# Moving the issue of 182 expert weight pieces from SyncE's queue to GpSimd's queue

## The chip, the cores and the metric

The kernel runs on one core of a Trainium2 chip. The core has TensorE (PE in the rows; its weight loads are PEld), VectorE (DVE), ScalarE (ACT), GpSimd (POOL), SyncE (SP), 16 DMA engines, an on-chip memory of 128 partitions, and the matmuls' result memory of 8 banks (`ps`). The metric is the device time of one execution in microseconds. An engine's instructions run in the order in which they are written; the engines meet through semaphores, and a DMA is issued by an engine and adds 16 to a semaphore when its data has landed. A DMA issued by SyncE goes by the hardware queue; one issued by GpSimd goes by the queue whose descriptors GpSimd's software writes.

## What is computed

One decoder layer on 256 tokens of 1024 float32 numbers: two attention mixers in parallel, their gated sum, and then a mixture of 32 experts, of which each token takes 4. The experts are the larger part:

```
logits = xt @ w_router + b_router
top_val, top_idx = lax.top_k(logits, TOP_K)          # 4 of 32
probs = softmax(top_val)
def expert_block(xb, e):
    g = minimum(xb @ w_gate[e] + b_gate[e], 7.0)
    u = clip(xb @ w_up[e] + b_up[e], -7.0, 7.0)
    a = g * sigmoid(1.702 * g) * (u + 1.0)
    return a @ w_down[e] + b_down[e]                 # times its probability, added to the token's row
x = x + moe(rmsnorm(x)); return rmsnorm(x)
```

Each expert has three matrices of 1024 x 1024 float32 numbers. All 32 experts' weights are read from device memory whatever the routing, 403 MB in total.

## The kernel before

The program is written engine by engine (`block.sync`, `block.gpsimd`, `block.scalar` and so on), with every wait written out by hand. It has two stages. The first, up to about 222 us of the span, does projections, attention, output projection, residual, norm and routing. The second does the 32 experts.

**Pieces.** A weight matrix is loaded as two pieces of 2 MiB: `expert_v[m][e, j]` is 128 partitions times 4 rows of 1024 numbers, so each partition gets one run of 16 KiB. There are 6 pieces to an expert (`PIECES`) and 192 in all, numbered n in the order in which TensorE uses them; the table `ORDER` names expert, matrix and half of each. They go through a ring of 10 buffers (`RING = 10`); piece n lies in `ring[n % 10]`. The buffers are spread over memory that earlier parts used and so bear different names in the rows: `pool` (seven of them), `attn`, `slot_wv` and `slot_gt`.

**Users.** `product` on TensorE runs twice 8 matmuls of 512 columns on each piece (L1044), in two halves of the array, and the last one adds 1 to `pieces_used`. Before a piece it waits at L1036 for the semaphore of the ring slot, `ld_ring[n % 10]`, to reach the count that the helper `landed` gives. `five` runs five experts; it is written out once for the first five and then stands in a hardware loop of 5 turns; `last_pair` does experts 30 and 31 together, with the last piece loaded as three DMAs (`ld_last`), of 1 MiB and twice 512 KiB. Between the products TensorE picks the next expert's tokens (L980), turns them (L700), adds the biases (L1028) and adds the outputs of the experts before (L1063).

**Issuers.** SyncE issues the first ten pieces at L369 as their buffers come free in the first stage, then four small loads of `b_down` (L420) behind a wait for the routing weights, and then the 182 pieces from n = 10 on (L422 to L428), each behind `pieces_used >= n - 9`, that is when TensorE has used the piece that lay in the buffer before. Behind them stand the load of the last norm's gain `g_fin` into the buffer `slot_gt` (L431, 512 KiB, behind `pieces_used >= 189`), a loop for experts with over 64 tokens, which has no turn with these inputs, and the four stores of the output (L446).

**GpSimd** computes six reciprocal roots of the norms, each one `pow` on a column (L456) behind a wait for `var_ready`: two at the start, two behind the residual, two at the end. It does nothing else.

## Time and profile before

| | us |
|---|---|
| median of 3 runs | 1140.3 |
| lowest and highest of them | 1139.89 and 1141.5 |
| the profiled execution's own time | 1140.3 |
| its span, first to last instruction | 1138.4 |
| TensorE busy | 1090.7 |
| VectorE busy | 307.0 |
| ScalarE busy | 215.5 |
| GpSimd busy | 3.6 |
| packets of SyncE's queue, share of 16 DMA engines | 92.2% |

The profiled execution took the median's time, and 1.9 us of it lie around the span. Matmuls are pipelined and their ends are modelled, so that a TensorE busy for 96% of the span need not be what sets its end. GpSimd's and SyncE's DMA issues are not counted as busy. TensorE's granted clock was at its upper level, 2.4 GHz, in all 40 slices.

### The profile page before, as it was taken

To read this page: it belongs to the slowest core of one execution; us is meant where nothing else is said; L and a number is where in the kernel's file an instruction comes from. 1 tells how busy PE (TensorE), PEld (TensorE's weight loads), DVE (VectorE), ACT (ScalarE), POOL (GpSimd) and SP (SyncE) were. 2 spreads that over 40 slices of the span, in tenths; PEclk is the share of its full clock that TensorE was granted. 3 is DMA by queue.
4 is the path that set the end of the run, shared out by engine and by line. 5 is a ranking of instruction groups with operands and counts; after the bars stand their busy time and mean duration, and the time that the engine had idled before them with its cause. 6 is when DMAs were issued, how large, how long until landed. Compare 5 with 4: busy or idle time off the path is not lost.

```text
span 1138.4 us, 12258 instructions
## 1 busy us (share of the span) xinstructions
PE 1090.7 (96%) x5261; PEld 500.2 (44%) x5261; DVE 307.0 (27%) x689; ACT 215.5 (19%) x371; POOL 3.6 (0%) x11
## 2 busy tenths in 40 slices
PE   7999999999999999999999999999999999999997
PEld 6888889733343333333333333333333333333332
DVE  8566778411111111111111111111111111111122
ACT  5444656211111111111111111111111111111002
POOL 0000000000000000000000000000000000000000
PEclk9999999999999999999999999999999999999999
DMA  9854229999999999999999999999999999999995
GB/s 352 268 182 152 112 81 409 398 398 429 427 429 427 428 428 427 428 427 429 427 429 428 429 428 429 428 428 429 428 428 428 428 428 429 428 429 428 428 428 239
DMA packets 44841, 439.24 MB, mean 386 GB/s; under 512 B 3947, under 2 KB 5507, under 8 KB 20229
## 3 DMA queue, kind: packets, MB, share of 16 engines
q1 hardware_dynamic: 44788, 438.74, 92.2%
q8 instruction: 24, 0.39, 0.1%
q14 instruction: 13, 0.10, 0.0%
q10 hardware_dynamic: 16, 0.00, 0.0%
HBM read 437.68 MB, written 1.05 MB: 385 GB/s over the span
## 4 chain that ended last, share of the span: by engine, by line
PE 79%; DMA 15%; DVE 2%; ACT 1%; issue 1%; POOL 0%; DVEq 0%; ACTq 0%; POOLq 0%
PE ps L1044 48%; DMA pool<-in_w_up_dram 11%; PE ps L1063 5%; PE ps L700 5%; DMA pool<-in_w_down_dram 4%; PE ps L980 4%; PE ps L730 2%; PE ps L780 2%; PE ps L738 2%; PE ps L1028 2%; ACT o_t L634 1%; PE ps L833 1%; PE ps L834 1%; PE ps L835 1%; DVE w_lo L1225 1%
## 5 line engine op out<-in xcount | busy, mean ns | idle before, releaser
L1044 PE MATMUL ps<-pool,o_t 128*64 128x512 f32 x2144 | 481.3, 595 | 20.5 <-ACT o_t L634 12.8
L1044 PEld LDWEIGHTS ps<-pool,o_t 128*64 128x64 f32 x2144 | 150.3, 137 | 309.1 <-issue 282.1
L1496 DVE TENSOR_SCALAR v_tok<-ps 128x512 f32<-128x512 f32 x32 | 22.1, 692 | 504.3 <-PE ps L1044 504.3
L634 ACT ACTIVATE o_t<-ps 128x512 f32<-128x512 f32 x32 | 19.1, 597 | 315.8 <-PE ps L700 315.7
L641 ACT ACTIVATE attn<-ps 64x512 f32<-64x512 f32 x60 | 35.5, 592 | 217.7 <-PE ps L1044 217.0
L1044 PE MATMUL ps<-slot_wv,o_t 128*64 128x512 f32 x304 | 69.4, 598 | 4.4 <-issue 4.4
L1044 PE MATMUL ps<-slot_gt,o_t 128*64 128x512 f32 x304 | 69.4, 598 | 4.2 <-ACT o_t L634 4.1
L1044 PE MATMUL ps<-attn,o_t 128*64 128x512 f32 x320 | 72.2, 592 | 0.4 <-DMA attn<-in_w_up_dram 0.4
L1063 PE MATMUL ps<-attn,o_t 128*128 128x512 f32 (+1 forms) x152 | 71.6, 600 | 0.8 <-DVE attn L1569 0.8
L621 ACT ACTIVATE attn<-v_tok 128x512 f32<-128x512 f32 x32 | 20.2, 630 | 228.0 <-DVE v_tok L1496 228.0
L980 PE MATMUL ps<-xs,work 128*64 128x512 f32 x256 | 60.7, 593 | 0.0
L700 PEld LDWEIGHTS ps<-cst,work 128*128 128x128 f32 (+1 forms) x268 | 33.1, 173 | 44.2 <-issue 41.5
L1502 DVE TENSOR_SCALAR a_rows<-ps 128x512 f32<-128x512 f32 x32 | 22.1, 692 | 107.4 <-PE ps L1044 107.4
L700 PE MATMUL ps<-cst,work 128*128 128x128 f32 (+1 forms) x268 | 47.4, 296 | 1.0 <-DVE work L1315 1.0
L1044 PEld LDWEIGHTS ps<-attn,o_t 128*64 128x64 f32 x320 | 23.5, 137 | 45.8 <-issue 43.3
L1044 PEld LDWEIGHTS ps<-slot_wv,o_t 128*64 128x64 f32 x304 | 21.4, 136 | 40.0 <-issue 40.0
L1044 PEld LDWEIGHTS ps<-slot_gt,o_t 128*64 128x64 f32 x304 | 20.3, 136 | 40.7 <-issue 35.3
L833 PE MATMUL ps<-h_hi,w_hi 128*128 128x256 f32 x128 | 37.9, 296 | 0.0
L1063 PEld LDWEIGHTS ps<-attn,o_t 128*128 128x128 f32 (+1 forms) x152 | 26.5, 190 | 25.4 <-issue 22.4
L834 PE MATMUL ps<-h_lo,w_hi 128*128 128x256 f32 x128 | 36.1, 282 | 0.0
L835 PE MATMUL ps<-h_hi,w_lo 128*128 128x256 f32 x128 | 36.1, 282 | 0.0
L1456 DVE CAST pick_bias<-cst 128x128 fp32r<-128x128 f32 x32 | 7.3, 228 | 97.8 <-PE ps L1044 97.8
(195 smaller groups left out, 960.3 us busy)
## 6 DMA issues: line engine op xcount, KB each, us to landing
pool<-in_w_gate_dram SPq DMA_DIRECT2D x45, 2048.0 KB, 29.9
pool<-in_w_up_dram SPq DMA_DIRECT2D x45, 2048.0 KB, 28.8
pool<-in_w_down_dram SPq DMA_DIRECT2D x44, 2048.0 KB, 29.5
attn<-in_w_gate_dram SPq DMA_DIRECT2D x7, 2048.0 KB, 29.4
slot_wv<-in_w_up_dram SPq DMA_DIRECT2D x7, 2048.0 KB, 27.0
slot_gt<-in_w_down_dram SPq DMA_DIRECT2D x7, 2048.0 KB, 34.7
slot_gt<-in_w_up_dram SPq DMA_DIRECT2D x6, 2048.0 KB, 23.6
attn<-in_w_down_dram SPq DMA_DIRECT2D x6, 2048.0 KB, 27.4
```

The source lines that it names most:

```text
L634: act.activation(dst.rearrange("p (h j) c -> p j h c", h=2), ps[:, G, :].rearrange("p (j h c) -> p j h c", h=2, c=SLOTS), ACT.Copy)\
L641: act.activation(y_group[SLOTS * side:SLOTS * side + SLOTS, 512 * h:512 * h + 512], ps[SLOTS * h:SLOTS * h + SLOTS, DN, :], ACT.Copy).then ...
L700: return pe.transpose(out_ap, in_ap, ident[0:n, 0:n])
L730: mm = pe.matmul(ps[:, bank, 0:n], h_lo[:, b, k, :], w_hi[:, c % 2, k, 0:n], start=False, stop=(last and k == KT - 1))
L738: mm = pe.matmul(ps[:, bank, 0:n], h_hi[:, b, k, :], w_lo[:, c % 4, k, 0:n], start=False, stop=(last and k == KT - 1))
L780: pe.matmul(ps[:, bank, 0:n], h_hi[:, b, k, :], w_hi[:, c % 2, k, 0:n], start=(k == 0), stop=False)
L833: pe.matmul(ps[:, t % 2, 0:SEQ], w_hi[:, c % 2, k, cut], h_hi[:, :, k, :], start=(k == 0), stop=False)
L834: pe.matmul(ps[:, t % 2, 0:SEQ], w_hi[:, c % 2, k, cut], h_lo[:, :, k, :], start=False, stop=False)
L835: mm = pe.matmul(ps[:, t % 2, 0:SEQ], w_lo[:, c % 4, k, cut], h_hi[:, :, k, :], start=False, stop=(k == KT - 1))
L980: mm = pe.matmul(ps[SLOTS * h:SLOTS * h + SLOTS, X, :], sel[:, b, :], xs[:, b, 512 * h:512 * h + 512], start=(b == 0), stop=(b == NB - 1), ...
L1044: mm = pe.matmul(ps[SLOTS * h:SLOTS * h + SLOTS, bank, :], lhs[:, k, :], ring[(at + j) % RING][:, r, 512 * h:512 * h + 512], start=(k == 0 ...
L1063: mm = pe.matmul(ps[:, Y + 2 * b + h, :], sel_t[0:slots, P * b:P * b + P], y_group[0:slots, 512 * h:512 * h + 512], start=(first and b == ...
```

## The change

The wait on `pieces_used` and the DMA behind it, for the 182 pieces from n = 10 on, stand in GpSimd's program in place of SyncE's, between the fourth and the fifth `pow`. These pieces get ten semaphores of their own, `ld_soft`, and TensorE's waits and counts follow: the first ten pieces are waited for on `ld_ring`, the rest on `ld_soft`, one round less in count. Sizes, buffers, order and the conditions of issue are as before. SyncE keeps the first ten pieces, the `b_down` loads, `g_fin` and the stores.

```
@@ sync
-            for n in range(RING, E * PIECES):
-                sp.wait_ge(pieces_used, n - RING + 1)
-                if n == E * PIECES - 1:
-                    for q, r in enumerate((slice(0, 2), slice(2, 3), slice(3, 4))):
-                        sp.dma_start(ring[n % RING][:, r, :], expert_v[2][E - 1, 1][:, r, :]).then_inc(ld_last[q], 16)
-                else:
-                    expert, m, j = ORDER[n]
-                    sp.dma_start(ring[n % RING][:], expert_v[m][expert, j]).then_inc(ld_ring[n % RING], 16)
@@ gpsimd
-            for n in range(3 * NB):
+            def power(n):
                 pool.wait_ge(var_ready, n + 1)
                 pool.tensor_tensor(stat[:, 12 + n:13 + n], stat[:, 6 + n:7 + n], stat[:, 60:61], ALU.pow)\
                     .then_inc(rstd_ready, 1)
+            for n in range(2 * NB):
+                power(n)
+            for n in range(RING, E * PIECES):
+                pool.wait_ge(pieces_used, n - RING + 1)
+                if n == E * PIECES - 1:
+                    for q, r in enumerate((slice(0, 2), slice(2, 3), slice(3, 4))):
+                        pool.dma_start(ring[n % RING][:, r, :], expert_v[2][E - 1, 1][:, r, :]).then_inc(ld_last[q], 16)
+                else:
+                    expert, m, j = ORDER[n]
+                    pool.dma_start(ring[n % RING][:], expert_v[m][expert, j]).then_inc(ld_soft[n % RING], 16)
+            for n in range(2 * NB, 3 * NB):
+                power(n)
@@ product, on TensorE
-                        pe.wait_ge(ld_ring[(at + j) % RING], landed((at + j) // RING))
+                        arrived, count = landed((at + j) // RING)
+                        pe.wait_ge(arrived[(at + j) % RING], count)
@@ five
                 def landed(rounds):
-                    return (t * PER_TURN + (rounds + 1)) * 16
+                    if first and rounds == 0:
+                        return ld_ring, 16
+                    return ld_soft, (t * PER_TURN + rounds) * 16
```

On SyncE before, from the tenth piece to the third of those that move (`pool_51`, `pool_55`, `attn`, `slot_wv` are ring buffers):

```order
L369 DMA pool_55<-in_w_up_dram 128x4096 [waits logit_done]
L420 DMA o_t<-in_b_down_dram 32x256 [waits prob_ready]
L420 DMA work<-in_b_down_dram 32x256
L420 DMA w_rt<-in_b_down_dram 32x256
L420 DMA work<-in_b_down_dram 32x256
L428 DMA pool_51<-in_w_down_dram 128x4096 [waits pieces_used]
L428 DMA attn<-in_w_down_dram 128x4096 [waits pieces_used]
L428 DMA slot_wv<-in_w_gate_dram 128x4096 [waits pieces_used]
```

On SyncE now, from the tenth piece on, the load of `g_fin` follows the small loads directly:

```order
L370 DMA pool_55<-in_w_up_dram 128x4096 [waits logit_done]
L421 DMA o_t<-in_b_down_dram 32x256 [waits prob_ready]
L421 DMA work<-in_b_down_dram 32x256
L421 DMA w_rt<-in_b_down_dram 32x256
L421 DMA work<-in_b_down_dram 32x256
L423 DMA slot_gt<-in_ln_final_g_dram 128x1024 [waits pieces_used]
L425 TENSOR_LOAD over_i [waits over_ready]
```

The eleventh piece no longer stands behind the four small loads, and `g_fin` no longer behind the last pieces.

On GpSimd before, all that it has behind its first `memset` of the kernel's own:

```order
L452 MEMSET stat 128x2
L456 ISA
L456 TENSOR_TENSOR stat<-stat 128x1 [waits var_ready,neg_half]
L456 TENSOR_TENSOR stat<-stat 128x1 [waits var_ready] x5
L128 UNCONDITIONAL_BRANCH
```

On GpSimd now, the same place and, behind the dots, the end (the DMAs left out are those between the second and the last but one):

```order
L449 TENSOR_TENSOR stat<-stat 128x1 [waits var_ready,neg_half]
L449 TENSOR_TENSOR stat<-stat 128x1 [waits var_ready] x3
L461 DMA pool_51<-in_w_down_dram 128x4096 [waits pieces_used]
L461 DMA attn<-in_w_down_dram 128x4096 [waits pieces_used]
...
L461 DMA pool_51<-in_w_down_dram 128x4096 [waits pieces_used]
L458 DMA attn<-in_w_down_dram 128x2048 [waits pieces_used]
L458 DMA attn<-in_w_down_dram 128x1024 x2
L449 TENSOR_TENSOR stat<-stat 128x1 [waits var_ready] x2
```

The two last `pow` now stand behind all 182 pieces' waits and issues.

## Rows read from the trace of the kernel before

**Rows 1.** The page: span, and DMA busy share and rate in 40 slices.

```profile
span 1138.4 us, 12258 instructions
...
DMA  9854229999999999999999999999999999999995
GB/s 352 268 182 152 112 81 409 398 398 429 427 429 427 428 428 427 428 427 429 427 429 428 429 428 429 428 428 429 428 428 428 428 428 429 428 429 428 428 428 239
```

**Rows 2.** Stretches: length, busy of each engine, TensorE clock, DMA share, GB/s.

```profile
12.00:30.00 18.00, 18.00 (x81) 14.87 (x80) 17.83 (x34) 9.70 (x11) 0.00 (x0) 1.00 1.05 388
171.00:174.00 3.00, 2.87 (x34) 2.66 (x31) 3.00 (x3) 2.95 (x5) 0.00 (x0) 1.00 1.01 411
240.00:400.00 160.00, 154.24 (x687) 57.85 (x685) 25.72 (x57) 17.63 (x31) 0.00 (x0) 1.00 1.01 428
...
900.00:1110.00 210.00, 198.89 (x863) 69.43 (x864) 34.12 (x73) 21.85 (x39) 0.00 (x0) 1.00 1.01 428
```

**Rows 3.** L428 on SyncE's queue, pieces issued from 228 to 300 us.

```profile
DMA to landing us min/median/max: 9.4/12.4/16.5
```

**Rows 4.** The same, pieces issued from 1000 to 1085 us.

```profile
DMA to landing us min/median/max: 41.2/44.4/45.2
```

**Rows 5.** TensorE in order of time: each row ahead of an expert's first product.

```profile
506.44 0.50 PE L1028 MATMUL ps<-bias_tab,pick_bias 128*128 128x512 f32 x1
...
645.97 0.50 PE L1028 MATMUL ps<-bias_tab,pick_bias 128*128 128x512 f32 x1
...
895.92 0.49 PE L1028 MATMUL ps<-bias_tab,pick_bias 128*128 128x512 f32 x1
...
1101.26 0.51 PE L1028 MATMUL ps<-bias_tab,pick_bias 128*128 128x512 f32 x1
```

**Rows 6.** The chain that ended last, in order of time: start, us, what.

```profile
861.61 7.11 PE ps L1044 x32
868.72 0.02 issue
868.73 41.18 DMA pool<-in_w_up_dram
```

**Rows 7.** SyncE's queue in order of time, 226 to 256 us.

```profile
227.66 0.42 SPq L420 DMA_DIRECT2D work<-in_b_down_dram  x1
228.13 0.42 SPq L428 DMA_DIRECT2D pool<-in_w_down_dram  x1
231.05 0.35 SPq L428 DMA_DIRECT2D attn<-in_w_down_dram  x1
```

**Rows 8.** TensorE, the last piece of expert 0's first product pair, in order of time.

```profile
227.41 3.60 PE L1044 MATMUL ps<-attn,o_t 128*64 128x512 f32 x16
```

**Rows 9.** SyncE's and TensorE's rows at the end, in order of time.

```profile
1115.85 0.33 SPq L431 DMA_DIRECT2D slot_gt<-in_ln_final_g_dram  x1
1120.57 3.65 PE L1044 MATMUL ps<-pool,o_t 128*64 128x512 f32 x16 [1.32 <-DMA pool<-in_w_down_dram]
1124.03 3.63 PE L1044 MATMUL ps<-attn,o_t 128*64 128x512 f32 x16
```

**Rows 10.** GpSimd in order of time: its `pow` rows at the ends.

```profile
5.59 0.55 POOL L456 TENSOR_TENSOR stat<-stat 128x1 f32<-128x1 f32 x1 [4.77 <-DVE stat L1175]
...
1131.48 0.55 POOL L456 TENSOR_TENSOR stat<-stat 128x1 f32<-128x1 f32 x1 [914.90 <-DVE stat L1604]
```

**Rows 11.** VectorE by line and shape, 230 to 1110 us.

```profile
L1502 DVE TENSOR_SCALAR a_rows<-ps 128x512 f32<-128x512 f32 x32 | 22.1, 692 | 107.4 <-PE ps L1044 107.4
L1505 DVE SCALAR_TENSOR_TENSOR a_rows<-a_rows,v_tok 128x512 f32<-128x512 f32 x31 | 21.4, 692 | 1.1
L1456 DVE CAST pick_bias<-cst 128x128 fp32r<-128x128 f32 x31 | 7.1, 228 | 97.8 <-PE ps L1044 97.8
```

**Rows 12.** VectorE by line and shape, 1127 to 1139 us.

```profile
L1611 DVE TENSOR_SCALAR pool<-xs,stat 128x512 f32<-128x512 f32 x3 | 1.4, 483 | 0.1
```

**Rows 13.** What TensorE waited for, 230 us to the end.

```profile
PE ps L1044 <- ACT o_t L634: 16.9, 23, 0.9
```

**Rows 14.** DMA issues: KB, us from issue to landing.

```profile
o_t<-in_b_down_dram SPq DMA_DIRECT2D x1, 32.0 KB, 1.8
```

More of the change, by code:

```diff
@@ L261, in layer @@
         ld_ring = [sem(f"ld_ring{s}") for s in range(RING)]
+        ld_soft = [sem(f"ld_soft{s}") for s in range(RING)]
         ld_last = [sem(f"ld_last{r}") for r in range(3)]
@@ L1121, in landed_once @@
             def landed_once(rounds):
-                return 16 * (rounds + 1)
+                return ld_soft, 16 * rounds
             def last_pair():
@@ L1157, in landed_over @@
                     def landed_over(rounds):
-                        return (k + (rounds + 1)) * 16
+                        return ld_ring, (k + 2) * 16
                     gather(n)
```

## The prediction

> **What bounds the kernel now.** I read the slices first. From about 230 us to 1110 us the DMA engines are busy in every slice and move 427 to 429 GB/s [rows 1]; cut into stretches, the rate is 428 at the start and 428 at the end [rows 2]. TensorE is busy for 154 of 160 us in the same place, so by busy shares either could be the bound. What settles it is the time from issue to landing: 9.4 to 16.5 us for the first pieces [rows 3], 41 to 45 us for the last [rows 4]. A piece of 2 MiB (2.097 MB) takes 2.097 / 428 = 4.90 us of transfer, so some two or three pieces are under way at first and nine of the ten buffers at the end. TensorE begins with ten loaded buffers and eats up that stock.
>
> Its own pace shows where it still has stock: experts 10 to 14 take 645.97 - 506.44 = 139.5 us, 27.9 us each [rows 5]. The DMA engines need 6 x 4.90 = 29.4 us for one. The stock is gone near 896 us: from there to 1101.26 seven experts take 205.3 us, 29.3 each [rows 5], and the chain of waits goes from TensorE to a piece's landing at about the same place [rows 6]. So **the end is set by the stream of transfers**: it has no break between 232 us and the last piece, and its end is its start plus 182 pieces at 4.90 us (891 us). TensorE without any wait would have saved in those seven experts 205.3 - 7 x 27.9 = 10 us. Those two numbers are the tools for all that follows: 1% of rate is 8.9 us, and nothing that speeds transfers alone can give more than about 10 us.
>
> **The change, part by part.**
>
> *The rate of the stream.* The edit moves who writes the descriptors. The same bytes go through the same 16 engines, into the same buffers, each run 16 KiB long, and each piece's issue has the same condition. If packets stay whole, the rate stays 428 and this term is 0. The trace has no transfer issued by GpSimd, so I bound it from stretches that differ in packet size. With rows of 2 KiB (projection weights, 12 to 30 us) the full engines moved 388 GB/s; with rows of 4 KiB (output weights and the like, 171 to 174 us) 411; with 16 KiB 428 [rows 2]. If software cut the runs to 4 KiB: 891 x (428 / 411 - 1) = +37 us; to 2 KiB: 891 x (428 / 388 - 1) = +92 us. Below, the cap of TensorE's pace is -10 us. I take 0, since the instruction on either engine names the same shape, 128 runs of 4096 numbers, and 16 KiB is the size to which the row with 428 belongs.
>
> *The time of an issue.* SyncE's issue takes 0.42 or 0.35 us [rows 7]. GpSimd's own nearest row is a `pow` on one column, 0.55 us [rows 10]; writing 128 descriptors is more work. I take 1 us, with bounds of 0.35 and 4.9 us; above 4.9 GpSimd would be the bound itself. Below it, 181 of the 182 issues are hidden: a piece has at least one more ahead of it in the queue, since even at the start it lands over 9.4 us after its issue, of which 4.90 are its transfer [rows 3], and at the end 41 us. What an issue costs shows once, at the first piece, where the queue has run dry.
>
> *The first piece.* Before, SyncE issues it at 228.13 us, behind the last of four small loads at 227.66 [rows 7]; the piece that frees its buffer is done when the second piece's matmuls begin, near 227.58 (227.41 is the second's first start, and 16 matmuls overlap it by a little) [rows 8]. GpSimd waits for that alone and can start 0.5 us earlier. With 1 us for the issue in place of 0.42 it comes out at +0.1; I take +0.2. Bounds: -0.6 (an issue of SyncE's shorter 0.35 us) and +4 (an issue just under 4.9). The stream has no slack behind it, so this moves the end by as much.
>
> The Trainium skill (DMA: Bandwidth & Descriptors, Latency and other measured facts) gives a first byte after about 0.6 us for a hardware queue and about 1 us for the software queue. That would make this term -0.1 in place of +0.2; no row here has a software transfer to compare.
>
> *The gain `g_fin`.* Before, it stood in the same queue behind the last pieces and cost nothing. Issued at 1115.85 us [rows 9] on SyncE's queue, it no longer stands behind pieces that are in GpSimd's, and its 0.52 MB take turns with them: 0.52 / 428 = 1.2 us of transfer that now lies ahead of part of the last pieces. The last piece but one started its matmuls at 1120.57 us straight from its landing [rows 9]; in the 4.6 us since the issue, less the 1.8 us that even the small loads took to land [rows 14], `g_fin` gets perhaps 40% of its bytes through: +0.5 us. Bounds 0 and +1.2. The last piece's matmuls begin at 1124.03 behind the last but one's, and have their own quarter loads.
>
> *GpSimd's two last `pow`.* They now stand behind the last issue, whose wait is fulfilled with piece 181's use, 1085 us or so; the `pow` runs at 1131.48 [rows 10]. They have 46 us of cover: 0. The first `pow` of the kernel took 0.55 us like the one after 915 us of idling, so I add nothing for coming back to arithmetic. The middle two stand ahead of all issues.
>
> *TensorE's waits* are as many as before, on other semaphores: 0. *SyncE* loses 182 issues that nobody waited for: 0, beyond the two places above.
>
> Sum: 0 + 0.2 + 0.5 = **+0.7 us**, on 1140.3 (span 1138.4, and 1.9 around it): **1141.0 us**. The own range of this case is 1139.4 to 1142.6.
>
> **The rivals.**
>
> *(a) Slower, by a slightly lower rate.* Descriptors that software has written must be fetched by the engines, and an engine that lags holds up each piece, since a piece has landed only when all 16 are done. The stream is at 100% [rows 2], so every loss is paid 182 times: it decides from 0.18% of rate (+1.6 us, which with the +0.7 makes 2.3), 1% gives 8.9 + 0.7, 1150. Against: the same packets are merely queued in another way. The Trainium skill (DMA: Bandwidth & Descriptors, Latency and other measured facts) says that engines 7 and 15 are usually slower where descriptors come from the software rings, with no size; no row here separates the engines. I centre this case on 0.6%, 1146, with 1142.6 to 1156.
>
> *(b) Slower, by VectorE.* GpSimd's issue starts on the same event, a piece's last matmul, as VectorE's L1502 and L1505 (0.69 us each [rows 11]), which TensorE's turns and the next product depend on. TensorE already stood still 23 times for the copy at the end of that chain [rows 13], so there is no cover of its own. It decides from 10 / 32 = 0.3 us for an expert, the place at which TensorE's 10 us of slack are gone; a whole 1 us for each would give 32 - 10 = +22, 1163. Against: GpSimd's issue only writes, and neither L1502 nor L1505 runs longer than its 512 numbers ask at VectorE's usual pace in this stage, so there is no sign yet of a place where the two meet.
>
> That rule is the Trainium skill's (SBUF — State Buffer, SBUF: two separate sides): VectorE in a two-port mode and GpSimd lock each other out. The trace has such a speed only in the tail, 483 ns for 512 numbers at L1611 [rows 12] against 692 at L1502 and 228 ns for 128 at L1456 [rows 11], so by this rule the sum stays as it is.
>
> *(c) Packets cut to 4 KiB or 2 KiB*: +37 or +92, 1178 or 1233. *(d) GpSimd's issue is the bound*, over 4.9 us for each: at 5.5 us, 182 x 0.6 = +109, 1250. *(e) The software queue feeds at half the rate*: +891 us, 2031. The Trainium skill's table (DMA: Bandwidth & Descriptors, Measured) gives 79.0 us for 16 MB from GpSimd, which is half of the 425 GB/s in the same row; one of the two must be wrong, and the second agrees with 428.
>
> *(f) Faster.* The rate rises by over 0.35%, or the first piece starts over 3 us earlier. The second can't be: 0.5 us is all that the small loads held it. For the first nothing speaks but that the bound is above 428; it would give 1130 to 1138.
>
> *(g) That the change doesn't do what it says*, that pieces still go by the hardware queue, is excluded by the program's order, in which GpSimd has the DMAs.
>
> **How the numbers follow.** Forecast 0.52; (a) 0.27; (b) 0.05; (c) 0.04; (d) 0.02; (e) 0.02; (f) 0.08. About 0.2%, 2.3 us, is what a measurement of this kernel can tell from no change, and the forecast's own range lies inside it. Faster 0.08, same 0.52, slower 0.27 + 0.05 + 0.04 + 0.02 + 0.02 = 0.40. The range: the forecast's, all of (a) to 1156, and the nearer half of (f) down to 1137.5; left out are half of (f), most of (b), and (c) to (e), some 0.18.
>
> **What would show it.** Right: a new queue with 182 x 128 packets of 16 KiB, the stretches between 240 and 1110 us at 428 GB/s, TensorE's experts 10 to 14 at 27.9 us each, the step to 29.4 near 896 us, the last piece but one some 0.7 us later than 1120.57, and the `pow` rows at 0.55 us. The rate row is the one that decides between the forecast and (a), (c), (e), (f): a reading of 425 in place of 428 would be +6 us. (b) shows in VectorE's waits ahead of L1502 and in TensorE's pace before 896 us, with the rate falling only later. (d) shows in the times between issues. What would make me wrong most easily is the term that I set at 0 with no row of its own, the rate of software-fed transfers.

## Result: 0.38% slower, and the profile of the changed kernel

The changed kernel takes 1145.0 us (median of 7 runs, 1143.47 to 1146.88), the kernel before, run beside it, 1141.28 (7 runs, 1139.89 to 1143.02). The ratio is 1.0038, with an interval of 1.0028 to 1.0047: **slower by 3.7 us** by the two medians, by 4.3 with 3.2 to 5.4 by the ratio. The time lies in the range of the prediction, but not in the part of it that the forecast held: the forecast was +0.7 us and called no change. Two executions of `e5_drain` below, of 1201 and 1428 us at a mean granted clock of 0.91 and 0.75, were in a slow state and stand in no comparison.

The profiled execution of the changed kernel took 1146.88 us, the longest of the seven, with a span of 1145.0 (before: 1138.4). From its page, the busy times, TensorE's clock, the transfer rate in 40 slices, and the two large DMA queues (packets, MB, share of 16 engines):

```profile
PE 1093.7 (96%) x5261; PEld 501.3 (44%) x5261; DVE 307.0 (27%) x689; ACT 215.6 (19%) x371; POOL 103.1 (9%) x195
...
PEclk9999999999999999999999999999999999999999
...
GB/s 352 264 169 162 110 78 406 401 358 429 430 426 428 426 429 429 426 428 427 429 429 429 427 428 430 428 428 426 430 428 428 427 429 430 428 429 426 429 428 201
...
q0 software_dynamic: 26496, 381.69, 78.6%
q1 hardware_dynamic: 18292, 57.05, 13.3%
```

The new queue carries 381.69 MB, which is 182 pieces of 2.097 MB, and by the trace 23168 of its packets have 16 KiB: the runs stay whole. (The rest are 384 of the last piece's three smaller DMAs and 16 of 4 bytes for each of the 184 DMAs.) GpSimd's busy time rose from 3.6 to 103.1 us: other than was said ahead of the prediction, this engine's issues do count as busy. The rate in the long middle is what [rows 1] showed; only the ninth slice (229 to 258 us), the first of the moved pieces, is lower, at 358 in place of 398. A 9 in the row of the clock stands for 90% or more, so a short fall does not show there; the stretches below show one. By stretches (length, busy time of each engine, clock, DMA share, GB/s), and then what an issue takes on GpSimd (min/median/max in ns):

```profile
245.00:249.00 4.00, 3.74 (x10) 1.27 (x12) 0.12 (x1) 0.16 (x1) 0.00 (x0) 0.57 1.04 432
249.00:262.00 13.00, 13.00 (x61) 4.37 (x59) 0.51 (x1) 1.19 (x2) 1.87 (x4) 1.00 0.96 381
400.00:600.00 200.00, 194.78 (x866) 69.35 (x864) 32.16 (x70) 22.15 (x39) 23.22 (x43) 1.00 1.01 428
600.00:900.00 300.00, 291.94 (x1292) 104.98 (x1290) 51.05 (x112) 34.42 (x61) 35.11 (x65) 1.00 1.01 428
900.00:1110.00 210.00, 198.44 (x865) 69.06 (x863) 33.62 (x72) 22.14 (x40) 21.58 (x40) 1.00 1.01 428
```

```profile
L461 POOL DMA_DIRECT2D pool<-in_w_down_dram x42: 540/540/693, 229.4 to 1080.7; - x42
```

428 GB/s from 400 us to the end, as in [rows 2]: fed by software, the stream is as fast as before. An issue takes 0.54 us, and 0.69 us the first time. Two things are left that the page does not show at a glance, one at the end of the program and one at the start of the stream.

**At the end.** The last `pow` on GpSimd, and the instructions of the closing line L128 on GpSimd, ScalarE and SyncE (one source line, durations in ns, starts in us):

```profile
1137.57 0.55 POOL L449 TENSOR_TENSOR stat<-stat 128x1 f32<-128x1 f32 x1 [1.68 <-DVE stat L1613]
```

```profile
L128 POOLq DRAIN  x1: 7211/7211/7211, 1137.5 to 1137.5; - x1
...
L128 ACTq DRAIN  x1: 732/732/732, 1138.2 to 1138.2; - x1
...
L128 SPq DRAIN  x1: 7/7/7, 1142.8 to 1142.8; - x1
L128 SPq EVENT_SEMAPHORE  x1: 17/17/17, 1144.9 to 1144.9; - x1
```

DRAIN is an instruction that stands at the end of every engine's program without being written in the kernel. GpSimd's closing DRAIN lasts 7.2 us, from 1137.5 to 1144.7. SyncE, which waits for the last store to land, is through at 1142.8 and then waits for the others; all engines end together at 1144.9. In the kernel before the same instruction took 0.65 us and SyncE's stores were last:

```profile
L128 POOLq DRAIN  x1: 649/649/649, 1133.7 to 1133.7; - x1
...
L128 SPq DRAIN  x1: 7/7/7, 1138.2 to 1138.2; - x1
```

What SyncE waited for on that line (us in total, times, longest) says the same, first in the kernel before, then in the changed one. The second row of each is the meeting of the engines, which the profile puts down to TensorE's sequencer; that GpSimd is the late one is seen from its DRAIN. This wait grew from 0.2 to 2.2 us:

```profile
SPq L128 <- DMA out_dram<-pool: 2.1, 1, 2.1
SPq L128 <- PEq L128: 0.2, 1, 0.2
```

```profile
SPq L128 <- DMA out_dram<-pool: 2.5, 1, 2.5
SPq L128 <- PEq L128: 2.2, 1, 2.2
```

From the start of the last `pow` to the end of the span it is 4.68 us before and 7.41 after: **+2.7 us**. The 7.41 recur in every profile with a DRAIN of 7.21 us. Where the stores end the span the distance varies, from 4.19 to 5.49 us over the seven profiles of this document that have a short DRAIN there, so from run to run the DRAIN costs 1.9 to 3.2 us.

**At the start.** The chain of waits ends as before, with one long step to the last piece but one and the matmuls behind it; this is how [rows 6] goes on in each kernel, first before, then after:

```profile
1076.89 43.54 DMA pool<-in_w_down_dram
1120.57 7.10 PE ps L1044 x32
```

```profile
1080.72 43.56 DMA pool<-in_w_down_dram
1124.41 7.10 PE ps L1051 x32
```

These matmuls come 3.84 us later. To see where that arises I take all times from the start of TensorE's first product with a weight piece (223.93 us before, 225.38 after), which comes before the first moved issue has any effect. The difference of 1.45 us between the two is not the change's, then: in both kernels the stage ahead is the same code, and over the 13 profiles of this document the point varies from 223.9 to 225.7 us, whichever queue carries the pieces. The landings against that point, worked out from the issue and landing times of the trace, in us:

| | piece 12 | 14 | 20 | 189 | 190 | last product ends |
|---|---|---|---|---|---|---|
| before | 23.46 | 33.24 | 62.61 | 891.62 | 896.51 | 903.73 |
| after | 23.75 | 35.45 | 64.84 | 893.68 | 898.90 | 906.12 |
| changed kernel, second profile (`e9_after`) | 24.04 | 33.79 | 63.62 | 892.26 | 897.49 | 904.72 |

From piece 20 to 189 it takes 829.0 us before and 828.8 and 828.6 after: no loss in 169 pieces. All that is lost in the stream is lost before piece 20 (+2.23, in the other profile +1.01) and at piece 190, which lands 5.22 us after 189 in place of 4.89 (+0.33). What differs between the two profiles of the changed kernel is TensorE's clock, which fell to its lower level, 1.2 GHz, from 245 to 249 us in the first (PEclk 0.57 above) and not in the second; piece 14's issue came 1.7 us later for it, and the stream has a gap there. In the profile of before no such fall lies in the stream's first pieces.

So for the profiled runs: 1.45 (stage ahead) + 2.39 (last product) + 2.73 (tail) = 6.6 us, which is the spans' difference. The first two contain what differs from run to run; the 3.7 us of the medians are what has to be explained.

### The profile page after: what moved, and what is told of

Read it like the earlier page. It is cut to its first block, busy times and chain, and to the rows that moved or that the text cites. A ratio compares the mean times of both kernels' runs of the same rounds, so it can differ in the third digit from the quotient of the medians.

```text
span 1145.0 us, 12258 instructions
## 1 busy us (share of the span) xinstructions
PE 1093.7 (96%) x5261; PEld 501.3 (44%) x5261; DVE 307.0 (27%) x689; ACT 215.6 (19%) x371; POOL 103.1 (9%) x195
## 3 DMA queue, kind: packets, MB, share of 16 engines
q0 software_dynamic: 26496, 381.69, 78.6%
## 4 chain that ended last, share of the span: by engine, by line
PE 79%; DMA 15%; DVE 2%; ACT 1%; issue 1%; POOL 0%; DVEq 0%; ACTq 0%; POOLq 0%
PE ps L1051 48%; DMA pool<-in_w_up_dram 11%; PE ps L1070 5%; PE ps L706 5%; DMA pool<-in_w_down_dram 4%; PE ps L986 4%; PE ps L736 2%; PE ps L786 2%; PE ps L744 2%; PE ps L1034 2%; ACT o_t L640 1%; PE ps L839 1%; PE ps L841 1%; PE ps L840 1%; DVE w_lo L1234 1%
## 5 line engine op out<-in xcount | busy, mean ns | idle before, releaser
L461 POOL DMA_DIRECT2D pool<-in_w_up_dram x43 | 23.2, 540 | 203.5 <-PE ps L1051 198.0
L461 POOL DMA_DIRECT2D pool<-in_w_gate_dram x42 | 22.7, 540 | 166.3 <-PE ps L1051 166.3
```

The source lines that it names most:

```text
L461: pool.dma_start(ring[n % RING][:], expert_v[m][expert, j]).then_inc(ld_soft[n % RING], 16)
```

## Experiments

All have names of pieces by their number n. "Landing" is against TensorE's first product, as above. The kernel before ran beside each: 1140.71 us beside `e1` to `e4`, 1140.95 beside `e5`, `e6`, `e7` and `e9`, 1140.37 beside `e8`, `e10` and `e11`.

### Some of the pieces by GpSimd: e1_ten, e2_first_hard, e4_early_soft

The three share one edit; only `SOFT` differs (`range(20, 30)`, `range(30, 192)`, `range(10, 90)`), and TensorE's waits and loops follow it:

```
@@ sync
+            for n in range(RING, E * PIECES):
+                if n not in SOFT:
+                    issue(sp, n, ld_ring)
@@ gpsimd
-            for n in range(RING, E * PIECES):
-                pool.wait_ge(pieces_used, n - RING + 1)
...
+            for n in SOFT:
+                issue(pool, n, ld_soft)
```

> Only pieces 20 to 29 go by GpSimd, the other 172 by SyncE's queue as before; they have landed some 840 us before the end. With all 182 on GpSimd its last DRAIN took 7.21 us (1137.53 to 1144.74) where it took 0.65 us before, and every engine's end waits for it. Theory 1 (the drain pays for each DMA that GpSimd issued): 10 DMAs in place of 184, so some 6.6 x 10 / 184 = 0.4 us on top of 0.65: 1.0 us, hidden behind the stores; time as before (1141.3 within 1). Theory 2 (a fixed price of having used the software queue at all): again about 7 us, and 1143.3, 2 us slower than before. g_fin stands behind the last pieces again, and pieces 10 to 19 start by the hardware queue.

Ten pieces by GpSimd: 1140.86 us, ratio 1.0001 (0.9992 to 1.0009). The DRAIN:

```profile
L130 POOLq DRAIN  x1: 1489/1489/1489, 1134.9 to 1134.9; - x1
```

1.49 us, over by 1136.4 and hidden behind the stores, which end the span at 1139.7.

> Pieces 10 to 29 by SyncE, 30 to 191 by GpSimd. In the changed kernel piece 12 landed 0.3 us late and piece 14 1.9 us late behind the piece before it, because so early only two pieces are under way and one takes 9.7 to 10.0 us from issue to landing by the software queue (9.4 to 9.7 by the hardware queue). Theory start-up: with the first twenty on the hardware queue the landing of piece 20, counted from TensorE's first product, is as before (286.54 - 223.93 = 62.6 us; 66.0 or so in the changed kernel's profile, of which 1.7 come from a fall of TensorE's clock that may or may not recur), and the time is 0.3 us (2 us where the clock falls in both) under the changed kernel's 1145.0. Rival: the start costs nothing, all of the 3.7 us lie at the end, then 1145.0 again. The last DRAIN stays near 6.5 us (164 DMAs).

162 pieces by GpSimd, the first twenty by SyncE: 1142.38 us, 1.0011 (1.0002 to 1.0021).

```profile
L130 POOLq DRAIN  x1: 5576/5576/5576, 1135.4 to 1135.4; - x1
```

The last `pow` starts 5.77 us before the end of the span (before: 4.68). Piece 189 lands at 891.09, no later than before, and 190 5.30 us behind it. The time is 2.6 us under the changed kernel's 1145.0, where 0.3 was expected: 1.6 of it is the shorter DRAIN, and the start was worth more than the 0.3. The 1.7 us that remain to the kernel before are met by 1.1 (tail) and 0.4 (piece 190).

> Pieces 10 to 89 by GpSimd, 90 to 191 by SyncE. The 80 software DMAs have all landed 580 us before the end. Theory 1a (the drain walks every DMA ever issued, landed or not): 0.65 + 6.6 x 80 / 184 = 3.5 us of DRAIN, which begins when the fifth pow is through and would end near the stores' landing: little or nothing exposed, 1141.6. Theory 1b (it pays only for what is still to be retired when it is reached, or for those that landed lately): 0.65 us. Theory 2 (fixed): about 7 us and 2 us exposed, 1143.5. Its start is that of the changed kernel.

80 pieces by GpSimd, of which the last landed over 480 us before the end: 1145.25 us, 1.0034 (1.0022 to 1.0045), and

```profile
L130 POOLq DRAIN  x1: 7211/7211/7211, 1136.7 to 1136.7; - x1
```

The DRAIN goes neither by what is under way (nothing is) nor by how much was issued: 80 transfers cost 7.21 us, 164 cost 5.58, 184 cost 7.21. Nor is it a fixed price, since 10 transfers cost 1.49. It fits 0.65 us and 82 ns for each transfer that GpSimd's queue still has on its books (that there are such books is my reading of these times; no view shows them): (1.49 - 0.65) / 10 = 0.084, (7.21 - 0.65) / 80 = 0.082. With 164 and 184 issued it would be 60 and 80 entries, so that 104 would have been given back by then in both. An entry stays on the books long after the transfer has landed; what gives it back is not shown, and that the queue then needs room is a guess.

The end of the stream in this kernel is 1 us later than the model gives: piece 180 is at its place, 188 is 1 us late. I have no cause for it, and it is part of the 1145.25.

### The two other terms: e3_gain_soft, e5_drain, e6_all_three, with the control e9_after

`e3_gain_soft` moves the load of `g_fin` (its wait and its DMA) from SyncE to GpSimd, behind the last piece:

```
@@ gpsimd, behind the pieces
+            pool.wait_ge(pieces_used, E * PIECES - 3)
+            pool.dma_start(g_fin, ...).then_inc(ld_gfin, 16)
```

> The changed kernel with g_fin issued by GpSimd too, behind the pieces, as it stood behind them on one queue before. In the changed kernel the last piece but one landed 5.22 us behind its forerunner in place of 4.89, and g_fin's 0.52 MB shared the engines with it. Theory: the 0.33 us come back (landing to landing 4.89), so 1144.7 against 1145.0; the DRAIN stays at 7 us, one DMA more. Rival (g_fin had no part): 5.2 us again and no change.

1145.59 us, 1.0037 (1.0023 to 1.0052). Piece 190 lands 4.90 us after 189, as before the change, where the changed kernel has 5.22: the 0.33 us are `g_fin`'s. The total does not show it. The profile has the fall of the clock at 245 us (piece 20 at 65.02), and an interval of 3 us can't resolve a third of one. The DRAIN has one entry more:

```profile
L128 POOLq DRAIN  x1: 7292/7292/7292, 1137.3 to 1137.3; - x1
```

> The changed kernel again, unaltered, beside the next three on one chip. So far: 10 DMAs on GpSimd gave a last DRAIN of 1.49 us, 80 gave 7.21, 164 gave 5.58, 184 gave 7.21, 185 gave 7.29. That fits one entry at 82 ns and 0.65 us besides, if the entries left at the end are 10, 80, 60, 80 and 81: the ring holds about 113 DMAs and gives back some 104 landed ones when it is full, and nothing before. So 184 DMAs must give 7.21 us again, whatever TensorE's clock does; the span ends 7.4 us behind the start of the last pow, where it was 4.7 before. Time 3.7 us (start-up 0.65, g_fin 0.33, DRAIN 2.7) over the kernel before, 1.9 more in executions in which TensorE's clock falls at 245 us.

The changed kernel again, on another chip: 1145.51 us, 1.0041 (1.0027 to 1.0054). Its DRAIN is the same to 2 ns, and the span ends 7.41 us after the last `pow` starts; SyncE now waits 3.4 us for the others:

```profile
SPq L128 <- PEq L128: 3.4, 1, 3.4
```

`e5_drain` is the changed kernel with one line more, a drain of GpSimd's own between its last issue and the fifth `pow`, where it has time to spare:

```
+            pool.drain()
             for n in range(2 * NB, 3 * NB):
                 power(n)
```

> The changed kernel with one more DRAIN on GpSimd between the last issue and the fifth pow. Theory (the price is the walk over entries that nobody has given back): from 1086 us on this drain has 45 us of cover; it goes through the 71 landed entries at once and then waits for the nine or so that are under way, so it ends with the last landing, 1130 us, ahead of the fifth pow's 1135. The DRAIN at the end falls from 7.21 to about 0.65 us, the span ends 4.7 us behind the last pow's start, and 2.7 us of the change's 3.7 come back. Rival (a DRAIN behind software DMAs takes 7 us each time): the end stays as it is. Second rival (the new drain holds up the fifth pow): the pow starts later than before relative to TensorE's last matmul.

1142.53 us, 1.0014 (1.0004 to 1.0024): 3.0 us less than the control. The new DRAIN (one source line) begins at 1083.6, waits for the transfers to land and ends at 1132.1, 3.3 us after the last of them has landed and 1.8 us ahead of the fifth `pow`; TensorE's last product and the norm behind it cover it, though with little to spare: the fifth `pow` starts 3.82 us after the last product ends, in the changed kernel 3.83. What stands at the end of the program then finds empty books:

```profile
L462 POOLq DRAIN  x1: 48479/48479/48479, 1083.6 to 1083.6; - x1
```

```profile
L128 POOLq DRAIN  x1: 651/651/651, 1136.1 to 1136.1; - x1
...
L128 SPq DRAIN  x1: 7/7/7, 1141.5 to 1141.5; - x1
```

This is direct evidence for the largest term: not a transfer, an issue or a wait for data is changed but the place of the long DRAIN. Its size is less sure than its being there: the two ratios (1.0041 and 1.0014) each have an interval of over 2 us, and in this profile the stores end the span 5.49 us after the last `pow`, so that it shows only 1.9 us of the gain.

`e6_all_three` takes all three terms away: pieces 10 to 29 by SyncE, 30 to 191 by GpSimd, `g_fin` behind them on GpSimd, and the drain under cover.

> All three causes taken away at once: pieces 10 to 29 by SyncE, 30 to 191 by GpSimd, g_fin by GpSimd behind them, and the covered DRAIN ahead of the fifth pow. If start-up (0.65), g_fin (0.33) and DRAIN (2.7) are all there is, 162 pieces by the software queue cost nothing: the time is the kernel before's, within 0.5 us, and piece 189 lands at the same time after TensorE's first product as with the hardware queue (891.1 to 891.6 us). If the rate of the software queue has any part, it is over by that part: 0.05% would be 0.4 us.

1141.39 us, 1.0008 (0.9999 to 1.0017). Piece 189 lands at 891.24, 190 4.88 us later, the last product ends at 903.35 (before: 891.62, 4.89, 903.73), and the closing DRAIN takes 0.65 us. 162 pieces fed by software cost nothing measurable once the ends are taken care of. It does not beat the kernel before; nothing here has shown a gain that it could bring.

### The start of the stream: e7_halves, e8_small_late, e10_start

If the stream has no slack behind its start, it must also be possible to gain there. These three are the kernel before, with SyncE issuing everything. `e7_halves` issues pieces 10 to 17 as two halves, the first as soon as TensorE has done with the first half of the buffer:

```
+            for n in HALVED:                       # range(10, 18)
+                for h, used in enumerate((half_used, pieces_used)):
+                    sp.wait_ge(used, n - RING + 1)
+                    sp.dma_start(ring[n % RING][:, 2 * h:2 * h + 2, :], ...)
```

> The kernel before (all on SyncE), with pieces 10 to 17 loaded as two halves of 1 MiB, the first issued when TensorE has used the first half of the old piece. My prediction held that a shift of the stream's start moves the end by as much. The traces say that the start is bound at piece 14: issued 23.56 us after TensorE's first product, landed 33.0 to 33.2, just what its own 9.4 to 9.7 us of issue to landing allow. With halves it can land up to 1.75 us earlier, and pieces 15 to 20 then bind in their turn. Theory (the end is the stream's start plus bytes): piece 20 lands 1.5 to 2.5 us earlier than 62.4, and the whole takes as much less: 1138.2 to 1139.2. Rival (TensorE's pace binds as well, or halves cost rate): no change beyond 0.5 us.

1141.32 us, 1.0002 (0.9993 to 1.0011): my expectation of a gain failed. Piece 12 lands at 22.97, 0.5 us earlier, piece 14 at 32.91, but piece 20 at 62.75 and the last product ends at 903.68, where they were. The half pieces have runs of 8 KiB and move at a lower rate: from piece 11 to 17 they land 5.01 us apart for a whole piece, where it is 4.89 in the kernel before.

`e8_small_late` moves the four `b_down` loads (32 KB each) from ahead of piece 10 to behind it:

```
-            sp.wait_ge(prob_ready, NB)
-            for q in range(4): ... b_down ...
+                if n == RING:                      # behind the issue of piece 10
+                    sp.wait_ge(prob_ready, NB)
+                    for q in range(4): ... b_down ...
```

> The kernel before, with the four small loads of b_down (0.47 us of SyncE's queue each) issued behind the eleventh piece and not ahead of it. Of the step that the stream has no slack behind its first piece: the eleventh piece is issued 3.7 to 3.8 us after TensorE's first product in place of 4.2, every later landing is 0.4 to 0.5 us earlier against that product, and the last product ends 903.2 to 903.3 us after it in place of 903.7; the time is 0.4 us under the kernel before, ratio 0.9996. The rival, that a shift at the start is taken up by a wait of SyncE for a free buffer further on: the landings of pieces 20, 100 and 189 stand as before and the last product ends at 903.7.

1141.05 us, 1.0007 (0.9998 to 1.0016). The issue is where I expected it, 3.69 us in place of 4.20. But the small loads now run inside the full stream, and cost it more than that: from 235 to 238.5 us it moves 371 GB/s in this kernel, 421 in the kernel before:

```profile
235.00:238.50 3.50, 3.50 (x19) 1.14 (x16) 1.32 (x8) 0.00 (x0) 0.00 (x0) 1.00 1.09 371
```

```profile
235.00:238.50 3.50, 3.50 (x20) 1.17 (x18) 0.94 (x6) 0.00 (x0) 0.00 (x0) 1.00 1.00 421
```

Piece 12 lands at 23.69, 0.23 us late. What matters is what becomes of that: +0.23 at piece 20, +0.25 at 189, +0.28 at the end of the last product. Taken alone this is weak, since profiles in which the pieces up to 19 are issued by the same code differ by as much (piece 12 at 23.18 to 23.46). All 13 profiles together say it better: piece 20 lands between 62.33 and 65.02, and the way from there to piece 189 takes 828.6 to 829.4 us, but for `e4_early_soft` with its unexplained 1 us (830.1). A shift at the start is carried through the stream undiminished. The expectation's size and sign were wrong, and the step that it tested, that the stream has no slack behind its start, holds.

`e10_start` puts both together, for pieces 10 and 11 alone, with `b_down` behind them.

> The kernel before, with its eleventh and twelfth pieces each as two halves, the first half of the eleventh issued when TensorE has done the first half of its first product, and the b_down loads behind these two pieces. If the stream's start sets the end: the first half is issued 2.0 to 2.2 us after TensorE's first product (before 4.2 for the whole piece), the stream runs on from there without a gap, every landing from piece 13 on is 1.8 to 2.1 us earlier, the last product ends at 901.7 to 902.0 us in place of 903.7, and the time is 1.8 to 2.0 us under the kernel before, ratio 0.9983. If the start is taken up further on (by buffers that come free only at TensorE's pace in the first expert): the landings are earlier by under 0.5 us from piece 20 on, and the time is within 0.5 us of the kernel before.

1141.98 us, 1.0009 (1.0000 to 1.0018). The first half is issued at 1.98, as expected, and piece 11 is there 0.67 us earlier (17.90), piece 12 0.19. Piece 14 is late (33.66, before 33.24), and the last product ends at 904.37. Around piece 14 the stream has a hole, where the kernel before (second fence) has none:

```profile
251.00:254.00 3.00, 3.00 (x15) 0.82 (x12) 0.00 (x0) 1.19 (x2) 0.00 (x0) 1.00 1.02 366
```

```profile
251.00:254.00 3.00, 3.00 (x15) 1.05 (x17) 0.00 (x0) 1.11 (x2) 0.00 (x0) 1.00 0.98 421
```

Piece 14's issue stands at 23.56 in all of these kernels, since its buffer comes free then, at TensorE's pace in the first expert. So whatever is won ahead of it is lost again in front of it: the stream's start is bound twice, by the issue of piece 10 and by that of piece 14, and a kernel that begins earlier merely waits there. The second answer of the expectation is right in that the gain is taken up on the way. It is wrong in size: pieces 14 and 20 land 0.4 us later than before, and the time is 1.0 us over the kernel before by the ratio and 1.6 by the medians, not within 0.5. That excess I can't explain. None of the three beats the kernel before.

### A sharp test of the books, and a switch between queues: e11_most_soft

`SOFT = range(10, 120)`, 110 pieces by GpSimd, then 72 by SyncE.

> The changed kernel with pieces 10 to 119 on GpSimd (110 transfers) and the rest on SyncE. If GpSimd's last instruction takes 0.65 us and 82 ns for each transfer that its ring still holds, and the ring holds some 113 before it gives any back: it takes 9.7 us (0.65 + 110 x 0.082), the longest of all runs here, for the last of these transfers landed 350 us earlier, and the time is 2.5 us over that of the changed kernel, some 1148 us, ratio 1.006. The rivals: it goes by all that were issued, then 110 take less than the 7.2 us that both 80 and 184 took only by chance of another law; it goes by those that have not landed, then it is under 1 us; it is capped at 7.2 us, then it is 7.2 us and the time is that of the changed kernel, ratio 1.004.

```profile
L130 POOLq DRAIN  x1: 9661/9661/9661, 1144.5 to 1144.5; - x1
```

9.66 us, where 0.65 + 110 x 0.082 gives 9.67. No other answer of the expectation comes near. By this law all 110 were on the books, though the last had landed 340 us before.

The time missed the expectation by far: 1156.76 us, 1.0146 (1.0131 to 1.0162), where 1148 was expected. The DRAIN is worth what was expected (the span ends 9.86 us after the last `pow` starts); the rest is time that TensorE lost by waits that the kernel didn't have before: its last product ends at 913.13, 8.4 us later than in `e9_after`, though piece 189 lands at 893.43, at its usual place. Here TensorE, and not the stream, sets the end. Its longest waits between 600 and 830 us (us in total, times, longest):

```profile
PE ps L1065 <- DMA pool<-in_w_up_dram: 9.4, 2, 6.1
PE ps L1065 <- ACT o_t L654: 4.3, 6, 0.9
PE ps L1065 <- DMA pool<-in_w_down_dram: 4.2, 1, 4.2
```

Piece 119, the last by GpSimd, is issued at 739.9 and lands at 801.8; piece 120, the first by SyncE, is issued at 745.4 and lands at 759.2. While both queues have pieces waiting, the pieces of each land 9.8 us apart in place of 4.9: the engines serve the two queues by halves, and the later pieces get in ahead of those that TensorE needs next. Piece 113, the last ahead of that, landed at 746.1, and at 4.9 us each piece 119 would have come at 775.5: it is 26 us late. `e4_early_soft` has the same picture at its switch (piece 85 landed at 608.1, piece 89 at 645.4 in place of 627.7; piece 90, issued by SyncE at 606.0, at 620.3), 18 us late, but there TensorE had stock for it, and no wait for a transfer shows. That is `g_fin`'s term, on a larger scale. The switches near piece 30 in `e1_ten`, `e2_first_hard` and `e6_all_three` make piece 29, the last of the old queue, 6 to 8 us late too (113.75 in `e2_first_hard`, before 106.66), and cost nothing at the end, since TensorE has stock there.

## Where the prediction was right and where it was wrong

That the time lies in the stated range is luck: the range reaches so far only for the sake of rival (a), and (a)'s mechanism, a lower rate, did not occur. The forecast itself was 3 us short, for the most part by a term that it had put at 0.

**The bound: right.** The stream sets the end, and a shift at its start reaches the end undiminished (828.6 to 829.4 us from piece 20 to 189, wherever piece 20 lands, in all profiles but `e4_early_soft`). One reading was off: the prediction has 427 to 429 GB/s from about 230 us, but in [rows 1] the slice from 228 to 256 us has 398. The stream is not yet full there, and that is where the start's term arises.

**Rate, 0 taken: right**, and it was the term that the text called the most doubtful. 428 GB/s in every stretch; 828.6 to 828.8 us for pieces 20 to 189 against 829.0; `e6_all_three`, with 162 software pieces, ends its last product 0.4 us ahead of before. TensorE's pace is what it was: experts 10 to 14 take 139.5 us in `e9_after` as in [rows 5]. (a), (c), (e) and (f) fall with it, and (d) with an issue of 0.54 us; (a) too, though 1145.0 us is near its 1146: the mechanism is another. Whether single engines are slower, as (a) has it, no view here separates; the rate shows no loss by it. Half the rate, as in (e), is excluded by the 428.

**The time of an issue: right in substance.** I took 1 us; it is 0.54, the first 0.69. It is hidden in the middle of the stream. "181 of the 182 issues are hidden" is too strong: at piece 14 and around it the stream is just as tight as at the first, and there the buffers come free late.

**The first piece, +0.2 taken: under-sized, and at the wrong piece.** GpSimd starts at 3.98 against TensorE's first product, SyncE at 4.20, so its issue begins 0.2 us earlier, where I had 0.5, and the piece lands at 13.65 in both profiles. But from piece 11 on it starts 0.28 us later than SyncE for the same event (7.41 against 7.13; 23.83 against 23.56), and takes 0.2 us longer. Why it starts later is open. By piece 14 that is 0.2 to 0.55 us (`e5_drain` 33.45, `e4_early_soft` 33.65, `e9_after` 33.79, before 33.24). By piece 20 it has become 0.45 to 1.5 us in the three profiles without the fall of the clock at 245 us and 1.4 to 2.4 in the three with it (`e11_most_soft`, the changed kernel's first profile, `e3_gain_soft`); `e1_ten`, `e2_first_hard` and `e6_all_three`, whose first pieces go by SyncE, are at 62.33 to 62.55, no later than before. So it belongs to who issues the first pieces, and its size varies from run to run. From issue to landing the first pieces take 0.3 us longer than [rows 3] (first fence: L461, pieces issued from 228 to 300 us) and the last as long as in [rows 4] (second: from 1000 to 1085 us):

```profile
DMA to landing us min/median/max: 9.7/12.7/16.7
```

```profile
DMA to landing us min/median/max: 40.9/44.1/45.0
```

The Trainium skill (DMA: Bandwidth & Descriptors, Latency and other measured facts) gives a first byte after about 1 us for the software queue against about 0.6 for a hardware queue; the 0.3 us are of that size, though they are taken from the start of the issue and hold its 0.2 us of greater length. The sum by that figure, -0.1, was further off than the +0.2.

**`g_fin`, +0.5 taken: right**, 0.33 measured (it lands 7.8 us after its issue; in the kernel before, behind the pieces in one queue, it took 10.8), and it vanishes when the load stands in the same queue (`e3_gain_soft`, `e6_all_three`).

**GpSimd's end, 0 taken: the step that failed.** The text says of the two last `pow` "they have 46 us of cover: 0", and that is so: they run at the same distance behind the last product as before. But it stopped at the last instruction of GpSimd that the source shows. The program ends with a DRAIN on every engine and a meeting of all of them, and on GpSimd this takes 7.2 us once its queue has carried transfers. It has no cover but the stores: the end slips by 2.7 us by the distance from the last `pow` (before to after), 3.0 by the medians of `e9_after` and `e5_drain`. The row of 0.65 us stood in the trace of before, with the others of L128, 4 us off the end. Nothing in that trace tells the 82 ns for each entry, but GpSimd's end was a term to be bounded from both sides and not left out.

Put together: 2.7 + about 0.7 + 0.33 = 3.7 us. The 0.7 is chosen from the low half of the start's spread and not measured; with 1.0, the middle of the profiles without the fall, the sum is 4.0. Measured are 3.7 by the medians in the first set of runs (3.2 to 5.4 by the ratio) and 4.6 (3.1 to 6.2) in the second, so the terms fit, and the start's is the least sure. The largest is shown by taking it away, `g_fin`'s by the landing of one piece, the start's by leaving the first twenty on SyncE.

**The rival (b)**, VectorE held up by GpSimd, did not occur: TensorE's waits for `o_t` in the changed kernel are what they were in [rows 13], and VectorE's two instructions still take 0.69 us:

```profile
PE ps L1051 <- ACT o_t L640: 16.9, 23, 0.9
```

## What to carry to other kernels

Ask of an engine that is given DMAs not only what its issues cost, but what it has to clear at the program's end: on GpSimd that was 0.65 us and 82 ns for each transfer on the books. An estimate from the tails above is that the stores cover some 41 to 57 of them here ((4.19 to 5.49, less 0.85) / 0.082, where 0.85 us is what the distance from the last `pow` has besides the entries). A drain of its own, put where the engine has nothing to do, takes it out of the end for one line. A stream that one queue feeds should not be changed to another where its reader has no stock, nor have an urgent load put into a second queue beside it: two full queues shared the engines by halves here (9.8 us from piece to piece in each, in place of 4.9), and what is needed next falls behind what was issued last. With stock, as near piece 30, the same switch cost nothing.

## What the runs showed of the hardware that I had not expected

- GpSimd's DRAIN takes longer by transfers that have long landed, though not simply by their number: 1.49 us for 10 transfers, 7.21 for 80, 9.66 for 110, 5.58 for 164, 7.21 for 184, 7.29 for 185. Transfers that landed over 300 us earlier count in full. By the law of 82 ns, none had been given back at 110, 104 at 164, and still 104 at 184 and 185; how and when between 110 and 164 is open. `g_fin`'s 0.5 MB added the same 81 ns as a piece of 2.1 MB, so bytes are not what counts; whether it is the transfer or its 128 rows, which all of them have, no run separates.
- Two full queues share the engines evenly: pieces of each landed 9.8 us apart, alone 4.9.
- 128 KB of small loads inside the full stream cost it 0.4 us by the rate from 235 to 238.5 us ((421 - 371) x 3.5 / 428) and 0.7 by the landings of one profile of each kernel; ahead of the stream they had delayed the first piece's issue by 0.5.
- TensorE's clock fell to 1.2 GHz for 3.4 us at 245 us in some profiles (a mean of 0.57 over the 4 us shown above, which is 3.4 us at half the clock), at 272 or later in others, and not at all within the stream in the profile of before. The fall at 245 us stands in three of the six profiles in which GpSimd issues the first pieces and in none of the seven in which SyncE does; that is too few to say that the change brings it about, and no experiment tests it. Ahead of piece 4's product TensorE has the same gaps of 0.51 and 0.73 us in both profiles of the changed kernel, and in one of them the clock falls there and in the other not. At 245 us it delays piece 14's issue by 1.7 us, and piece 20 lands some 1 us later in the mean of the three profiles with it than in that of the three without, though the two groups touch; later on the stock absorbs it (`e6_all_three` has three falls behind 270 us and lands piece 189 at 891.24). What decides between these cases is open.
